# Attention of a hybrid decoder step: one half of the samples started in the last query tile, and head results turned back by transpositions

**Profile.** One profiled execution on the slowest core, in us unless ns is written; L12 is line 12 of the kernel. 1 busy time (PEld: TensorE's weight loads), 2 busy tenths in 40 slices (PEclk: granted clock), 3 DMA queues, 4 the chain that ended last, 5 costly groups with the idle time before them and its releaser, 6 DMA issues. The chain is left out here.

```text
span 1133.8 us, 15415 instructions
## 1 busy us (share of the span) xinstructions
PE 1067.4 (94%) x5985; PEld 931.0 (82%) x5985; DVE 585.9 (52%) x1121; ACT 450.5 (40%) x761; POOL 180.7 (16%) x259
## 2 busy tenths in 40 slices
PE   6999999999998889999999888999999999999996
PEld 4889889999997667787777675788799899998884
DVE  4544221123322468787788534544589756555213
ACT  4331121110033457677667504122257655564101
POOL 2110568000004222220200000000112000000000
PEclk9999999999998689999999955999999999999999
DMA  8361002121114000000002620322320111131222
GB/s 295 118 211 63 19 4 63 38 55 39 39 38 149 1 1 1 1 1 1 1 12 64 203 96 1 130 79 94 108 65 19 38 56 39 38 149 61 84 89 79
DMA packets 64566, 74.82 MB, mean 66 GB/s; under 512 B 13793, under 2 KB 48657, under 8 KB 64494
## 3 DMA queue, kind: packets, MB, share of 16 engines
q1 hardware_dynamic: 61902, 70.77, 19.6%
q0 software_dynamic: 2496, 3.04, 0.8%
q10 hardware_dynamic: 96, 0.03, 0.0%
HBM read 62.19 MB, written 16.34 MB: 69 GB/s over the span
## 5 line engine op out<-in xcount | busy, mean ns | idle before, releaser
L1380 PE MATMUL ps<-h1T_hi,w_c_hl 128*128 128x352 f32 x768 | 148.7, 326 | 2.6 <-DVE h1T_lo L2265 1.5
L1380 PE MATMUL ps<-hT_hi,w_fm_hl 128*128 128x352 f32 x768 | 145.5, 324 | 1.5 <-DVE region_w L1988 1.5
L1380 PEld LDWEIGHTS ps<-h1T_hi,w_c_hl 128*128 128x128 f32 x768 | 127.9, 188 | 4.8 <-ACT region_w L1347 1.7
L1384 PE MATMUL ps<-ident,region_w 128*128 128x128 f32 (+2 forms) x730 | 117.7, 290 | 14.6 <-ACT region_w L1194 6.8
L1380 PEld LDWEIGHTS ps<-hT_hi,w_fm_hl 128*128 128x128 f32 x768 | 127.4, 188 | 2.0 <-issue 2.0
L1384 PEld LDWEIGHTS ps<-ident,region_w 128*128 128x128 f32 (+2 forms) x730 | 95.6, 151 | 39.8 <-DVE p_hl L2166 9.3
L2166 DVE TENSOR_TENSOR p_hl<-ps,p_hl 128x512 fp32r<-128x512 f32 x132 | 91.2, 691 | 60.4 <-ACT p_hl L1202 58.9
L1202 ACT CAST p_hl<-ps 128x512 fp32r<-128x512 f32 x132 | 77.1, 584 | 78.8 <-PE ps L1384 78.3
L1380 PE MATMUL ps<-p_hl,v_hl 128*128 128x512 f32 x264 | 96.9, 449 | 7.1 <-DVE p_hl L2166 2.8
L1194 ACT ACTIVATE region_w<-region_w,negm 128x640 f32<-128x640 f32 (+7 forms) x128 | 94.0, 736 | 8.6 <-DVE negm L2141 7.2
L2141 DVE CUSTOM_DVE_ANT_0 region_w<-ps,region_w 128x640 f32<-128x640 f32 (+7 forms) x128 | 88.6, 699 | 5.8 <-PE ps L1380 5.4
(11 more groups left out here) (309 smaller groups left out, 1803.0 us busy)
## 6 DMA issues: line engine op xcount, KB each, us to landing
region_w<-in_x_prompt SPq DMA_DIRECT2D x16, 512.0 KB, 3.7
region_w<-in_w_in_c SPq DMA_DIRECT2D x16, 512.0 KB, 3.8
region_w<-in_w_in_a SPq DMA_DIRECT2D x12, 512.0 KB, 3.8
rel_rows_dram<-rel_line_dram SPq DMA_DIRECT2D x8, 576.0 KB, 12.8
region_y<-in_w_in_a SPq DMA_DIRECT2D x8, 512.0 KB, 6.4
region_w<-rel_rows_dram SPq DMA_DIRECT2D x16, 256.0 KB, 5.1
region_w<-in_w_out_a SPq DMA_DIRECT2D x2, 2048.0 KB, 12.4
x_dram<-region_w SPq DMA_DIRECT2D x8, 512.0 KB, 2.6
```

The source lines that it names most:

```text
L1380: return nc.tensor.matmul(out, l, r, start=start, stop=stop, skip_group_check=True)
L1384: return nc.tensor.transpose(out, x, ident[0:k, 0:k])
```

**Timings so far.**

- median of 3 runs: 1130.91 us (1128.89 to 1138.05)
- profiled execution, its own time: 1135.59 us
- its span: 1133.8 us
- mean granted clock: 0.958
- PE busy: 1067.4 us, 94%
- DVE busy: 585.9 us, 52%
- ACT busy: 450.5 us, 40%
- POOL busy: 180.7 us, 16%

**Reference program.**

```python
def nsa_block(qb, qpos, kc, vc, kc_end, ks_t, vs_t, kw, vw, wpos, rel_bias):
    ...
    s_c = jnp.einsum('btghd,bngd->bghtn', qg, kc).astype(f32) * scale
    ...
    o_c = jnp.einsum('bghtn,bngd->btghd', p_c.astype(vc.dtype), vc)
    ...
    o_s = jnp.einsum('bghtk,bgtkd->btghd', p_s.astype(v_s.dtype),
                     v_s.reshape(B, NSA_KV_HEADS, Tb, n_key, HEAD_DIM))
    ...
    o_w = jnp.einsum('bghtk,bkgd->btghd', p_w.astype(vw.dtype), vw)
    ...

def mixer_ab(...):
    ...
    o = (g[:, :, 0] * oc + g[:, :, 1] * osl + g[:, :, 2] * ow).astype(h.dtype).reshape(B, T, NSA_WIDTH)
    y_nsa = o * jax.nn.silu(z_nsa)
    ...
    out = jnp.einsum('bte,ed->btd', jnp.concatenate([y_nsa, y_g], axis=-1), w_out)
```

**Modification.** Two things. The back step now runs for each group instead of once for a pair of groups: four transpositions of 128x128 leave high and low parts side by side, VectorE scales all 512 columns, and GpSimd adds the parts in four additions instead of two. And the second half of the samples (f = 1) takes its first steps, down to the logits, between the turns of the last tile's last two groups; what is left of it is interleaved with the first half behind attention. Buffers are laid out anew for that, the loads of pages and windows have semaphores of their own, and the page numbers of the other half are read ahead.

```diff
@@ attention_steps
             steps.append(("copy_o", j))
+            soon.append([1 if i == 0 and g == 0 else 2, ("back", j)])
             if kind == "w":
-                soon.append([1 if i == 0 and g == 0 else 2, ("back", (i, g))])
                 if g == KVH - 1:
                     soon.append([4, ("out", i)])
@@
+EARLY = [("pages", 2, 4), ("means0", 2, 5), ("means1", 2, 6), ("means2", 2, 7), ("means3", 1, 0),
+         ("wins", 1, 1), ("cmp", 1, 3), ("score", 1, 4)]
+
+def with_samples(steps):
+    steps = list(steps)
+    for name, back, b in EARLY:
+        at = steps.index(("turn", (len(GROUPS) - back, b)))
+        steps.insert(at + 1, ("sample", name))
+    return steps
@@ buffers
-        gated = sb("gated", [P, 2, HPG, HD])
+        gated_w = sb("gated_w", [P, HPG, 2, HD])
+        gated = [view(region_q, 6 * TOK + 2 * P, HPG, 2, HD), gated_w[:, :, :, :]]
@@ order of the samples behind attention
-        SAMP_ORDER = [(x, f) for x in range(len(SAMP_PE) - 1) for f in (1, 0)]
+        SAMP_ORDER = [(0, 0), (4, 1), (1, 0), (5, 1), (2, 0), (3, 0), (4, 0), (5, 0)]
+        SAMP_EARLY = ["pages", "wins", "cmp", "score"]
+        def samp_bank(f):
+            return 4 * (1 - f)
@@ SyncE
+            sp.wait_ge(samp_q, 1)
+            sp.wait_ge(q_lo, 2 * PT)
+            sp.wait_ge(scores_done, 17 * (PT - 1) + 1)
+            for j in range(2 * HALF):
+                load_page(1, j, page_at(1, j))
+            pages = [page_at(0, j) for j in range(2 * HALF)]
+            sp.wait_ge(scores_done, len(units))
+            load_wins(1)
+            for j in range(2 * HALF):
+                load_page(0, j, pages[j])
             last_s = len(GROUPS) - 2
             sp.wait_ge(turned, bank_use["turn", (last_s, key_cols(*GROUPS[last_s][:2])[0] // P - 1)] + 1)
-            load_wins(1)
+            load_wins(0)
             load_outa()
@@ GpSimd
-                pool.wait_ge(bank_empty, bank_use["back", (i, g)] + 1)
+                j = 4 * i + 2 * g
+                pool.wait_ge(bank_empty, bank_use["back", j] + 1)
                 if i >= 1:
                     pool.wait_ge(turned, bank_use["out", i - 1] + 1)
-                pool.tensor_tensor(a, gated[:, 0], ac, ALU.add).then_inc(acc_half, 1)
-                pool.wait_ge(acc_half, 2 * i + g + 1)
-                pool.tensor_tensor(a, gated[:, 1], a, ALU.add).then_inc(acc_ready, 1)
+                pool.tensor_tensor(a, gated[0][:, :, 0], gated[0][:, :, 1], ALU.add).then_inc(acc_s, 1)
+                pool.wait_ge(acc_s, 2 * i + g + 1)
+                pool.wait_ge(bank_empty, bank_use["c_values", i] + 1)
+                pool.tensor_tensor(a, a, ac, ALU.add).then_inc(acc_part, 1)
+                pool.wait_ge(acc_part, j + 1)
+                pool.wait_ge(bank_empty, bank_use["back", j + 1] + 1)
+                pool.tensor_tensor(a, gated[1][:, :, 0], a, ALU.add).then_inc(acc_part, 1)
+                pool.wait_ge(acc_part, j + 2)
+                pool.tensor_tensor(a, gated[1][:, :, 1], a, ALU.add).then_inc(acc_ready, 1)
@@ ScalarE
+            sample_exps(1)
             act.wait_ge(bank_empty, len(bank_use))
             act.wait_ge(samp_q, 1)
             nc.scalar.copy(ya_part(0, 0), yT[:, :, tok(0)]).then_inc(ya_hi, 1)
+            sample_exps(0)
@@ TensorE
                 elif what == "back":
-                    i, g = n
-                    pe.wait_ge(o_copied, 4 * i + 2 * g + 2)
-                    for b in range(2):
-                        for c in range(HPG):
-                            m = mm(ps[:, 4 + k % 3, (b * HPG + c) * HD:(b * HPG + c + 1) * HD],
-                                   o_T[b][:, c * P:(c + 1) * P], two_i[:, :], True, True)
+                    pe.wait_ge(o_copied, n + 1)
+                    for c in range(HPG):
+                        m = flip(ps[:, 4 + k % 3, c * P:(c + 1) * P], o_T[n % 2][:, c * P:(c + 1) * P])
                     m.then_inc(turned, 1)
@@
+                elif what == "sample":
+                    b, h = samp_bank(1), halves[1]
+                    if n == "pages":
+                        pe.wait_ge(samp_q, 1)
+                        pe.wait_ge(logits_ready, len(units))
+                        turn_pages(1, b, h).then_inc(samp_pe[1], 1)
+                    elif n == "wins":
+                        turn_wins(1, b, h).then_inc(samp_pe[1], 1)
+                    elif n == "cmp":
+                        compress(1, b, h).then_inc(samp_pe[1], 1)
+                    elif n == "score":
+                        score(1, b, h).then_inc(samp_pe[1], 1)
+                    else:
+                        j = 2 * int(n[-1])
+                        page_means(1, b, h, (j, j + 1))
@@ VectorE
                 elif what == "back":
-                    i, g = n
-                    hs = slice(g * HPG, (g + 1) * HPG)
-                    link(v.reciprocal(inv[:, 1:3, hs], sums[:, i % 2, 1:3, hs]))
+                    kind, i, g = GROUPS[n]
+                    b, hs = n % 2, slice(g * HPG, (g + 1) * HPG)
+                    link(v.reciprocal(inv[:, 1 + b, hs], sums[:, i % 2, 1 + b, hs]))
                     g3 = gates[:, i, :].rearrange("p (b h) -> p b h", b=3)
-                    link(v.tensor_tensor(coef[:, 1:3, hs], inv[:, 1:3, hs], g3[:, 1:3, hs], ALU.mult))
+                    link(v.tensor_tensor(coef[:, 1 + b, hs], inv[:, 1 + b, hs], g3[:, 1 + b, hs], ALU.mult))
                     if i + g >= 1:
-                        dve.wait_ge(acc_ready, 2 * i + g)
-                    v.tensor_tensor(gated[:, 0], bank[:, 0:256].rearrange("p (c d) -> p c d", c=HPG),
-                                    spread(coef[:, 1, hs], HD), ALU.mult)
-                    v.tensor_tensor(gated[:, 1], bank[:, 256:512].rearrange("p (c d) -> p c d", c=HPG),
-                                    spread(coef[:, 2, hs], HD), ALU.mult).then_inc(bank_empty, 1)
+                        dve.wait_ge(acc_ready if kind == "w" else acc_s, 2 * i + g)
+                    v.tensor_tensor(gated[b].rearrange("p c a d -> p c (a d)"),
+                                    bank.rearrange("p (c x) -> p c x", c=HPG),
+                                    spread(coef[:, 1 + b, hs], 2 * HD), ALU.mult).then_inc(bank_empty, 1)
@@
+                elif what == "sample" and n in SAMP_EARLY:
+                    x = SAMP_EARLY.index(n)
+                    dve.wait_ge(samp_pe[1], x + 1)
+                    out[x](1, samp_bank(1), halves[1])
```

More of the change, by code:

```diff
@@ L200, in act_order @@
     for x in steps:
+        if x[0] == "sample":
+            continue
         if x[0] == "scores":
@@ L339, in half_buffers @@
             h.kTc = [view(kT[0], kT[1] + D * b, 2 * HALF * P) for b in range(2)]
[L340 to L353, removed]
+            h.result = view(region_w, at, P)
+            h.gate_rows = view(region_w, at + 128, 3, HEADS)
+            h.coef = view(region_w, at + 152, 3)
+            h.gate = view(region_w, at + 155, 3)
+            h.sums = view(region_w, at + 158, 3)
+            h.neg = view(region_w, at + 161, 3)
+            h.least = view(region_w, at + 164, 4)
+            h.mean = view(region_w, at + 168, 2, 16)
+            h.kc = view(region_w, at + 200, 16)
+            h.logits_c = view(region_w, at + 216, 16)
+            h.logits = [view(region_w, at + 240 + 288 * b, PAST + NS) for b in range(2)]
+            h.probT = [view(region_w, at + 816 + 384 * b, 3, P) for b in range(2)]
+            h.vc = view(region_w, own, P)
+            h.probT_c = view(region_w, own + P, P)
             return h
@@ L524, in build @@
         q_lo = sem("q_lo")
-        acc_half = sem("acc_half")
+        acc_part = sem("acc_part")
+        acc_s = sem("acc_s")
         p_hi = sem("p_hi")
@@ L535, in build @@
         acc_ready = sem("acc_ready")
-        samp_in = [sem("samp_in0"), sem("samp_in1")]
+        pages_in = [sem("pages_in0"), sem("pages_in1")]
+        wins_in = [sem("wins_in0"), sem("wins_in1")]
         samp_pe = [sem("samp_pe0"), sem("samp_pe1")]
@@ L595, in build @@
         units = attention_units()
-        steps = attention_steps()
+        steps = with_samples(attention_steps())
         bank_use = bank_uses(steps)
@@ L787, in _, with page_at, load_page @@
             sp.wait_ge(consts_in, NCONST)
[L788 to L801, removed]
+            def page_at(f, j):
+                at = f * 2 * HALF + j
+                return sp.value_load(pt_tab[0:1, at:at + 1], min_val=0, max_val=ins["cache_nsa"].shape[1] - 1)
+            def load_page(f, j, page):
+                sp.dma_start(pages_of[f][:, j, :],
+                             ins["cache_nsa"][0, bass.ds(page, 1), :, :, :, :].rearrange(
+                                 "a t k g d -> (a t) (k g d)")).then_inc(pages_in[f], 16)
             def load_wins(f):
@@ L1207, in _, with sample_exps @@
                     if n >= 2:
-                        pi, pg = GROUPS[n - 2][1:]
-                        act.wait_ge(turned, bank_use["back", (pi, pg)] + 1)
```

(130 more changed lines are left out.)

52 lines of the change are left out of this document (9 added, 43 removed).

**Outcome.** The edit saved 1.2% of the run time.

The changed kernel took 1116.27 us (median of 4, 1115.92 to 1120.11) against 1130.03 us: ratio 0.9883, 95% interval 0.9848 to 0.9918. Beside other experiments it was timed once more, 1116.66 against 1135.78 us, ratio 0.9840 (0.9812 to 0.9868); the kernel before varies more from one place to another than the changed one. The profiled executions have spans of 1133.8 us before and 1118.3 after.

A forecast was written before the change was run, and what follows sets the result against it. The prediction took TensorE to bound mid-attention and a chain of small half-clock steps the stretch behind it. Its terms, 8 + 2.5 + 11 - 6, took about 15.5 us off 1130.9: 1116 us, range 1105 to 1129.

The forecast's parts named there:

- The pace of attention: Middle of attention: TensorE, busy 46.98 of 50 us, sets the pace; 0.8 us saved on each of 16 pairs, 13 us.
- attention term: Middle of attention: 13 us saved on TensorE, less VectorE's roughly 0.9 us more a pair, counted as 8 us gained.
- The end of attention: End of attention, half clock: only the last group left to turn, four transpositions at about 1.1 us; 2.5 us gained.
- both terms: Samples: one half leaving the 43 us stretch behind attention gains 11 us; the early half adds 6 in the last tile.
- The sum: Whole kernel: 8 + 2.5 + 11 - 6, about 15.5 us off 1130.9, giving 1116 us.
- The way to a slower kernel: Attention: VectorE becomes the pace, its 14 extra us on the path, last tile stalled, near 1136 us; slower given 0.05.

**Why the time was right and one reason behind it was not.**

**What made the kernel faster.** Mostly the back step, and in it that each group is turned back by itself, at its own place, and no longer together with the other group of its pair. With the new back step alone, the samples left behind attention, the kernel took 1120.3 us against 1135.8, 15.5 less; with the early samples as well it was 19.1 less, on the same chip. In the traces the back step gives 7.9 us in attention's first seven query tiles and 3.6 in the last. The early samples cost the last tile 5.1 us (60.9 to 65.9) and save 11.1 behind attention (43.0 to 31.9); the medians leave 3.7 us of that.

**The pace of attention: the step that failed.** The prediction held that TensorE, busy 46.98 of 50 us, sets the pace, that the 0.8 us of TensorE saved on each pair is therefore the gain, and that VectorE, with a fifth of its time idle, could carry its 0.9 us more. Two runs say otherwise. With each group turned back by itself but still by the same number of fp32 products, so that nothing is saved on TensorE, the kernel took 1121.8 us; with the four transpositions 1119.9; before it took 1137.0. So splitting gives 15.2 of the 17.1 us, and the intervals of the two kernels overlap. And with VectorE's 512-column product done twice, 32 times 0.69 us plus a handover, the kernel was 25.0 us slower than with one. The cleanest view is of the fourth to the seventh tile, where the granted clock was 1.00 in these kernels (0.99 with the product twice) and two profiles with the same back step differ by less than 0.1 us. The length of these four tiles, then how long each engine was busy (TensorE, its weight loads, VectorE, ScalarE, GpSimd), for before, split by products but adjacent, split and apart, the new back step, and that with the product twice:

```profile
432.78:592.45 159.67, 147.79 (x932) 122.55 (x932) 127.43 (x305) 108.16 (x228) 33.20 (x42) 1.00 0.00 1
431.44:589.47 158.03, 148.09 (x934) 123.04 (x934) 131.17 (x323) 108.38 (x229) 33.18 (x42) 1.00 0.00 1
434.77:588.66 153.89, 146.36 (x926) 121.91 (x926) 127.78 (x319) 108.69 (x229) 32.47 (x41) 1.00 0.00 1
430.74:584.87 154.13, 139.37 (x860) 113.76 (x859) 132.30 (x320) 108.81 (x229) 44.86 (x58) 1.00 0.00 1
432.95:598.97 166.02, 141.23 (x858) 114.81 (x857) 143.59 (x337) 108.80 (x228) 44.84 (x58) 0.99 0.00 1
```

The product twice gives VectorE 11.3 us more and makes the tiles 11.9 us longer (a part of that is the clock, in the sixth tile), although VectorE looked a fifth idle. The transpositions take 7.0 us off TensorE and make the tiles no shorter. That VectorE's idle time lies between handovers, in a round of turn, cast and subtraction that cannot be made up once it is late, is argued; the run with the product twice does not tell VectorE's time from that of the bank it holds. The Trainium skill, "Perfetto Trace Analysis", section "Optimization Strategies", advises, where the matmul engine is idle waiting for others, to optimize the engines that block the critical path. The run with the product twice agrees from the other side: in a 50 us window TensorE fell from 44.63 to 42.74 us busy behind a slower VectorE.

**What splitting does.** Before, VectorE's reciprocal stood in its queue until the products of two groups, 2 us of TensorE's work, were done. Instructions on `inv` before, and what VectorE stood idle for ahead of them (us, times):

```profile
L2172 DVE RECIPROCAL inv<-sums x16: 202/203/204, 382.9 to 652.2; 128x8 f32<-128x8 f32 x16
...
  PE ps L1380: 11.5, 15
```

and after:

```profile
L2282 DVE RECIPROCAL inv<-sums x32: 166/173/180, 378.9 to 646.8; 128x4 f32<-128x4 f32 x32
...
  PE ps L1421: 1.3, 2
```

That sum needs care. One of the 15 waits, the last, is 5.04 us long and belongs to the end of attention:

```profile
652.16 0.20 DVE L2172 RECIPROCAL inv<-sums 128x8 f32<-128x8 f32 x1 [5.04 <-PE ps L1380]
```

In the middle they are short, 0.2 to 0.5 us each and 3.3 us in tiles 4 to 7. With the products split by group but both groups placed one right behind the other these 3.3 us were gone, and the four tiles were only 1.6 us shorter. Placing the groups apart gave 4.1 us more (158.0 to 153.9), and ScalarE's wait for the next turned block went from 1.84 to 0.60 us at such a place. But not all of the 4.1 us are the unbroken 2 us on TensorE. With adjacent groups GpSimd's first addition met VectorE's coefficients of the second group, which then took 0.71 us instead of 0.16, five times in these tiles, 2.7 us in all; with the groups apart this came nowhere in them. If those 2.7 us were paid in full, as VectorE's second product nearly was, the handover by group is worth some 4.3 of the 5.8 us and the broken block 1.4; if they cost nothing, 1.6 and 4.1. That is an estimate, and the division stays open: shown is that the two together give the 5.8 us. The wait that shrank most is VectorE's for ScalarE's cast (us, times, longest), in tiles 4 to 7 before and with the new back step:

```profile
DVE p_hl L2166 <- ACT p_hl L1202: 26.3, 48, 1.5
...
DVE p_hl L2171 <- ACT p_hl L1211: 18.8, 41, 1.3
```

In device time the kernel with adjacent groups is 12.0 us under before (1123.8 against 1135.8), but 3.3 of them lie behind attention, where no instruction differs.

**The clock's share.** The samples' stretch behind attention, with all its instructions, took 43.0 us in some profiles and 39.7 or 39.8 in others, as the granted clock came back from 0.50 to 1.00 later or sooner. Beside the second timing the kernel before had a mean clock of 0.956 to 0.961 in all its runs, the changed one 0.966 to 0.969. So some us of the 15.5 and 19.1 are the clock's; how many, and why the clock differs, no run here separates. The 5.5 us of tiles 4 to 7 are free of it.

**The transpositions themselves.** They are worth 3.4 us in the seven tiles (233.3 to 229.9), not 12.6, which is what 28 groups would save at 1.05 against 0.60 us each. All of it and more lies in the first three tiles, where the clock moved as well (second tile 32.0 to 30.6 us, third 29.5 to 27.3; the third tile of the same changed kernel took 27.3 in one profile and 28.5 in another). Later they lose as much as they gain (fourth 31.4 to 30.4, sixth 40.3 to 40.7, seventh 45.9 to 46.6), 153.9 to 154.1 us in the four tiles. The likely reason, argued from the busy times above, is that the product over 512 columns instead of 256, 0.69 against 0.42 us, gives VectorE 4.5 us more where TensorE saves 7.0. No run had the transpositions without the longer product, so what TensorE's time alone is worth stays open. The Trainium skill, "VectorE: DVE Perf Modes", section "Why PSUM operands drop a tier", keeps an fp32 operand from PSUM at the single rate; the two durations fit that, as 256 more columns took 0.27 us more, about one column per ns, and no run here shows a faster product to set beside them.

**The size of the attention term: right for a wrong reason.** 8 us were forecast in attention, 8.6 measured in its seven first tiles (237.9 to 229.3), 5.5 of them in tiles 4 to 7. The forecast took them for TensorE's saved instructions less VectorE's extra work; they came from splitting. That the size fits is luck.

**The end of attention: right in size, in part by luck.** 2.5 us were forecast for turning back only the last group there. From the last result's copy to the cast behind attention it is 6.2 us with the new back step against 9.0, 2.8 less. But the forecast took the last four transpositions at half clock, about 1.1 us; they ran at full clock, in 0.63 us. And without any transposition, split by products, this stretch was shorter still, 5.5 us: one group less to turn there and the full clock gave the gain, not the transpositions.

**The samples: both terms near.** 11 us were forecast behind attention, 11.1 measured; 6 forecast for the last tile, 5.1 measured. In the last tile TensorE's busy time rose from 49.8 to 56.1 us, 6.3 more. Stalls are in the price too, such as 1.02 us of TensorE behind a copy of 1.22 us. With the early samples but the old back step the granted clock fell to 0.50, the lower level of 1.2 GHz, within the last tile, eight small products went from 0.95 to 1.71 us, and the early half cost 10.0 us there instead of 5.1.

**The sum.** 15.5 us were forecast, 13.8 measured on the first chip and 19.1 on another. The traces lay the sum of the three stretches at 18.3 us, with 2.8 us given back outside of them. 1.5 of these lie behind the last milestone, where the clock of that one execution fell at 800 us for some 4 us; the other 1.3 no run explains.

**The way to a slower kernel.** The prediction held it unlikely that VectorE is the pace, and priced it at 1136 us. The mechanism was there all along. It did not make the kernel slower because the same edit took away waits: in tiles 4 to 7 VectorE was busy 4.9 us more (127.4 to 132.3), but stood idle 7.5 us less for ScalarE's casts and 3.3 us less for the turning back, and the tiles were 5.5 us shorter.

**What to carry to other kernels.**

Before pricing an instruction saved on the busiest engine, look at what the second engine waits for. In a round of three engines with only two blocks under way, an engine at 80% can be one whose every microsecond counts, and a quick test is to do one of its operations twice. Look for a block of work that keeps the round's first engine away from it, here 2 us on TensorE, and break it up with a step of the round between the parts; give each part its own buffer and handover, and look what the engines do at the new place, as an operation can take four times as long beside another engine's (0.71 against 0.16 us). A sum of waits can hide one long wait at the end (5.04 of 11.5 us), so read the waits one by one. Compare kernels in a stretch where the clock is the same, as the clock alone moved one stretch by 3.3 us. Work laid into the gaps of such a round costs by its stalls too, and the clock may fall.

**What was not expected of the hardware.**

A VectorE operation on 128x4 elements took 0.71 us instead of 0.16 when GpSimd's addition had started 0.04 us before it, and the two ended within 0.02 us of each other. In the kernel with adjacent groups this came at eight places.

TensorE's granted clock in the last tile depended on small shifts. From 640 to 650 us it was 1.00 in the changed kernel, where TensorE was busy 5.75 of 10 us, and 0.50 in the same window with the early samples and the old back step, where it shows 10.00 busy at the lower level. So the work in the window does not tell the level. The latter kernel's clock fell at about 637.4 us, just behind an idle stretch of TensorE of 1.22 us; in the changed kernel a like idle stretch of 1.02 us, at 628 to 629 us, was followed by no fall. What made the difference is not shown.
